# Routing one-hots: comparison and weight in one VectorE operation per token, and one plain fp32 product per token

## What was changed

Before, VectorE compares four tokens at a time for the second key, then multiplies the result by the high and by the low part of the weight, and TensorE adds two fp32r products. After, one tensor_scalar per token compares with the key and multiplies by the unsplit weight, and TensorE does one plain fp32 product. The split of the weights ahead of the stage is gone.

```diff
-            act.activation(chwh[:, :], chT[:, 2, :], ACT.Copy).then_inc(chw_hi, 1)
...
-            dve.wait_ge(chw_hi, 1)
-            lo(chwl[:, :], chT[:, 2, :], chwh[:, :]).then_inc(chw_set, 1)
-            dve.wait_ge(chw_set, 1)
...
             def one_hots(g, s):
                 if not isinstance(g, int) or g >= 2:
                     dve.wait_ge(r_done, g - 1)
-                toks = bass.ds(4 * g, 4)
-                key = iota[:, :].unsqueeze(1).to_broadcast([P, 4, P])
-                dve.tensor_tensor(oneJe[s][:, :, :], key, chT[:, 1, toks].unsqueeze(2).to_broadcast([P, 4, P]),
-                                  ALU.is_equal).then_inc(tk_chain, 1)
-                dve.tensor_tensor(oneI[s][:, :, :], key, chT[:, 0, toks].unsqueeze(2).to_broadcast([P, 4, P]), ALU.is_equal)
-                dve.wait_ge(tk_chain, TB * LINKS + g + 1)
-                dve.tensor_tensor(oneJh[s][:, :, :], oneJe[s][:, :, :],
-                                  chwh[:, toks].bitcast(fp32).unsqueeze(2).to_broadcast([P, 4, P]), ALU.mult)
-                dve.tensor_tensor(oneJl[s][:, :, :], oneJe[s][:, :, :],
-                                  chwl[:, toks].bitcast(fp32).unsqueeze(2).to_broadcast([P, 4, P]), ALU.mult).then_inc(one_set, 1)
+                for t in range(4):
+                    at = bass.ds(4 * g + t, 1)
+                    dve.tensor_scalar(oneJ[s][:, t, :], iota[:, :], chT[:, 1, at], chT[:, 2, at], ALU.is_equal, ALU.mult)
+                dve.tensor_tensor(oneI[s][:, :, :], iota[:, :].unsqueeze(1).to_broadcast([P, 4, P]),
+                                  chT[:, 0, bass.ds(4 * g, 4)].unsqueeze(2).to_broadcast([P, 4, P]),
+                                  ALU.is_equal).then_inc(one_set, 1)
...
-                    pe.matmul(o, oneJh[s][:, t, :], oneI[s][:, t, :], start=True, stop=False)
-                    mm = pe.matmul(o, oneJl[s][:, t, :], oneI[s][:, t, :], start=False, stop=True)
+                    mm = pe.matmul(o, oneJ[s][:, t, :], oneI[s][:, t, :], start=True, stop=True)
```

More of the change, by code:

```diff
@@ L252, in layer_kernel @@
         dots, scoef = sb("dots", 206, [P, SLOTS]), sb("scoef", 206.5, [P, SLOTS])
[L254 to L258, removed]
+        oneJ = [sb(f"oneJ{s}", 40 + 2 * s, [P, 4, P]) for s in range(2)]
+        oneI = [sb(f"oneI{s}", 44 + 2 * s, [P, 4, P]) for s in range(2)]
         RT = 64
@@ L337, in layer_kernel @@
         pq_hi, sc_done, sc_set = sem("pq_hi"), sem("sc_done"), sem("sc_set")
-        tk_chain, iota_in, tk_diff, tk_exp, tk_chosen, ch_turned, ch_set, chw_hi, chw_set = (
-            sem(n) for n in ("tk_chain", "iota_in", "tk_diff", "tk_exp", "tk_chosen", "ch_turned", "ch_set", "chw_hi", "chw_set"))
+        tk_chain, iota_in, tk_diff, tk_exp, tk_chosen, ch_turned, ch_set = (
+            sem(n) for n in ("tk_chain", "iota_in", "tk_diff", "tk_exp", "tk_chosen", "ch_turned", "ch_set"))
         one_set, r_done, r_set = sem("one_set"), sem("r_done"), sem("r_set")
```

## What the kernel has to compute

```python
idx = jnp.take_along_axis(cand_i, pos, axis=-1)      # i1 * N_KEYS + i2
w = jax.nn.softmax(top_s, axis=-1)
def one(args):
    hb, ib, wb = args
    a = jnp.einsum('td,thkd->thk', hb, u[ib], preferred_element_type=jnp.float32)
    coef = (wb * jax.nn.gelu(a, approximate=False)).astype(v.dtype)
    return jnp.einsum('thk,thkd->td', coef, v[ib])
```

## Baseline

| what | before |
|---|---|
| median of 3 runs | 4911.32 us (4906.25 to 4913.47) |
| span of the profiled execution | 4908.6 us |
| routing stage, first to last group | about 2531 to 2867 us |
| TensorE matmul busy in that stage | 327.04 of 336.00 us, granted clock 0.99 |
| VectorE busy in that stage | 327.36 us |
| ScalarE, GpSimd busy in that stage | 200.20, 163.68 us |
| VectorE L1651, L1653, L1655, L1657, 128x512, x96 each | mean 1168, 931, 770, 861 ns |
| VectorE L1365 tensor_scalar, 128x768, two operands | mean 621 ns |
| VectorE L1359 tensor_scalar, 128x1 | mean 154 ns |
| TensorE L2235, L2236, 128 columns, fp32r, x384 each | median 276, 275 ns |
| TensorE L2288, 512 columns, plain fp32, 4 in the program | recorded as 8, median 590 ns |

### Profiler output for the unedited kernel

One profiled execution on the slowest core, in us unless ns is written; L12 is line 12 of the kernel. 1 busy time (PEld: TensorE's weight loads), 2 busy tenths in 40 slices (PEclk: granted clock), 3 DMA queues, 4 the chain that ended last, 5 costly groups with the idle time before them and its releaser, 6 DMA issues.

```text
span 4908.6 us, 61497 instructions
## 1 busy us (share of the span) xinstructions
PE 4529.0 (92%) x23115; PEld 3858.2 (79%) x23115; DVE 2830.0 (58%) x3097; ACT 1645.8 (34%) x1746; POOL 1578.3 (32%) x643
## 2 busy tenths in 40 slices
PE   7899998999989999599999998999997999999997
PEld 2587777777767877488999998999995777777776
DVE  1234665545436653657789944444444677787777
ACT  0322232333331121224446543444442233332232
POOL 0002332000002310223544557887782233323320
PEclk9899999999989999699999999999998999999998
DMA  8325664000015652453336677777776999989885
GB/s 283 100 77 174 181 184 142 16 30 30 32 39 156 187 173 66 137 167 108 117 110 151 167 225 282 292 292 286 291 282 228 358 335 336 333 330 337 340 331 177
DMA packets 652126, 967.09 MB, mean 197 GB/s; under 512 B 122203, under 2 KB 520595, under 8 KB 599571
## 3 DMA queue, kind: packets, MB, share of 16 engines
q1 hardware_dynamic: 610979, 680.35, 42.0%
q0 software_dynamic: 40928, 285.23, 15.6%
q10 hardware_dynamic: 144, 0.52, 0.0%
HBM read 896.82 MB, written 69.21 MB: 197 GB/s over the span
## 4 chain that ended last, share of the span: by engine, by line
PE 55%; DMA 14%; DVE 11%; issue 10%; POOL 5%; ACT 4%; SPq 1%; DVEq 0%; ACTq 0%; POOLq 0%
PE pp L114 16%; PE pp L116 15%; PE pp L115 15%; DMA gel<-gelu_scratch 11%; POOL pTul L698 4%; DVE acc L1686 3%; PE pp L2175 3%; DVE vDl L1407 3%; DMA wm<-in_w_mod_dram 1%; PE pp L1806 1%; DVE mred L1287 1%; PE pp L1964 1%; PE pp L2236 1%; PE pp L2235 1%; ACT wh L776 1%
## 5 line engine op out<-in xcount | busy, mean ns | idle before, releaser
L698 POOL TENSOR_TENSOR pTul<-pT,pTuh 128x1024 fp32r<-128x1024 f32 x256 | 743.0, 2902 | 508.6 <-ACT pTuh L1056 494.7
L114 PE MATMUL pp<-h2h,pTuh 128*128 128x384 f32 x2048 | 733.0, 358 | 18.5 <-POOL pTul L698 17.5
L114 PE MATMUL pp<-vDh,coh 128*128 128x512 f32 x1536 | 617.7, 402 | 94.3 <-DVE col L1407 93.7
L116 PE MATMUL pp<-h2h,pTul 128*128 128x384 f32 x2048 | 691.7, 338 | 0.0
L115 PE MATMUL pp<-h2l,pTuh 128*128 128x384 f32 x2048 | 690.1, 337 | 0.0
L1673 DVE SCALAR_TENSOR_TENSOR ring<-ring,h2tok 128x2048 f32<-128x2048 f32 x128 | 347.8, 2720 | 490.0 <-DMA ring<-in_peer_u_dram,sidx 489.5
L115 PE MATMUL pp<-vDl,coh 128*128 128x512 f32 x1536 | 610.9, 398 | 0.0
L116 PE MATMUL pp<-vDh,col 128*128 128x512 f32 x1536 | 610.1, 397 | 0.0
L674 POOL TENSOR_TENSOR mbuf<-mbuf,silu 128x2048 f32<-128x2048 f32 x64 | 261.1, 4080 | 1003.4 <-DMA mbuf<-in_w_mod_dram 1002.7
L712 POOL DMA_INDIRECT ring<-in_peer_v_dram,sidx x128 | 319.1, 2493 | 771.0 <-DVE acc L1686 752.9
L1126 ACT ACTIVATE vDh<-vraw 128x2048 fp32r<-128x2048 f32 x128 | 245.3, 1917 | 668.4 <-PE pp L116 409.8
(11 more groups left out here) (343 smaller groups left out, 8849.3 us busy)
## 6 DMA issues: line engine op xcount, KB each, us to landing
pu<-in_peer_u_dram SPq DMA_DIRECT2D x128, 1024.0 KB, 6.8
vraw<-in_peer_v_dram SPq DMA_DIRECT2D x128, 1024.0 KB
mbuf<-in_w_mod_dram SPq DMA_DIRECT2D x64, 1024.0 KB, 5.7
wraw<-in_w_in_dram SPq DMA_DIRECT2D x48, 1024.0 KB, 8.3
wt<-route_scratch SPq DMA_DIRECT2D x128, 384.0 KB
gel<-gelu_scratch SPq DMA_DIRECT2D x128, 384.0 KB
wm<-in_w_mod_dram SPq DMA_DIRECT2D x16, 2048.0 KB, 8.4
gelu_scratch<-act_g SPq DMA_DIRECT2D x128, 192.0 KB
```

Of the source, the lines that this page charges most:

```text
L114: pe.matmul(out, lh, rh, start=first, stop=False)
L116: return pe.matmul(out, ll, rh, start=False, stop=last)
L698: pool.tensor_tensor(pTul[:, c, :], pT[:, c, :], pTuh[:, c, :].bitcast(fp32), ALU.subtract).then_inc(u_lo, 1)
```

## Forecast, written ahead of the run

The prediction took TensorE to bound the routing stage, with VectorE costing only TensorE's waits. With 11 us saved and 6 us lost, 5 us net, it forecast 4906 us, range 4893 to 4918.

## On the chip

New time over old: 0.9972, so close to no change.

| what | before | after |
|---|---|---|
| median, same chip runs | 4914.62 us | 4899.59 us |
| ratio of the times, 95% interval | | 0.9972 (0.9964 to 0.9979) |
| span of the profiled execution | 4908.6 us | 4901.3 us |

The kernel is 0.28% faster. By the interval (0.0021 to 0.0036 of 4914.6 us) that is a gain of 10 to 18 us. The two profiled executions differ by 7.3 us, and the stretches that the change does not touch differ by about as much between them: the last transpose of `chosen`, ahead of all changed work, starts at 2524.4 us in one and at 2517.9 in the other, and what follows the last routing group takes 2041.7 and 2050.7 us. The change is therefore read in its own stretch.

What follows compares the result with a forecast made beforehand.

Steps and rivals of the forecast that it cites:

- "Same": Whole kernel: the case that its time stays about the same, chance 0.60, against faster 0.30 and slower 0.10.
- 11 saved and 6 lost: Routing stage and the split ahead: 11 us saved in TensorE's waits, 6 us lost on its products, 5 us net.
- TensorE is full and all its work lies on the path: Routing stage: TensorE is the bound, busy 327.0 of 336.0 us; VectorE costs the path only TensorE's waits, 11.8 us.
- GpSimd has slack and moves nothing: Routing stage: GpSimd, like ScalarE, has slack and does not change the time; no size given.
- 10 to 11.8 us saved by VectorE's relief: Routing stage: VectorE's shorter operations and the dropped split remove TensorE's waits for one-hots, saving 10 to 11.8 us.
- nearly all of the waits go: Routing stage: nearly all of TensorE's 11.8 us in nine waits should go, including 3.1 us in the first.
- 6 us lost on TensorE: Routing products: eight plain fp32 halves cost 0.01 to 0.11 us more per group, 1 to 10 us, taken as 6.
- VectorE's own 1.3 to 1.7 us per group: Routing stage: VectorE's one 512-element and four 128-element operations take 1.3 to 1.7 us per group.
- strongest rival: Routing products: fp32 halves overlap badly at about 0.14 us, 26 us lost against 11 saved, 4926 us; no separate chance.

## Review

### Why the prediction was right in the time and short in the gain

The main cause of the measured gain is VectorE's lighter work per group of four tokens in the routing stage, the 336 us in which the weights of the chosen experts are made into a dense matrix. VectorE had needed 7.0 us for two groups where TensorE needed 6.8, so TensorE waited for VectorE's one-hots eight times for about 1.1 us, and once for 3.1 us at the start. With VectorE's side of the change alone, and two fp32r products per token as before, the stage fell from 335.7 to 322.7 us and the kernel to 0.9968 of its time before (0.9955 to 0.9982). With TensorE's side alone, one plain fp32 product per token behind VectorE's old operations, the stage stayed at 336.1 us.

- **The time: 4906 us predicted, 4899.59 us measured,** inside the range of 4893 to 4918. "Same" had the highest chance, 0.60, and a ratio of 0.9972 is within 2% of 1, so the likeliest case came. The gain was forecast as 5 us, from 11 saved and 6 lost, and measured as 15.0 us by the medians (10 to 18 by the interval). Both terms erred to the same side, and the traces locate 15.1 saved and 5.0 lost. The time came closer than the gain, since the kernel before ran at 4914.62 us beside the changed one and the forecast had started from 4911.32.
- **That TensorE is full and all its work lies on the path was half of it.** With one fp32r product per token in place of the plain fp32 one, the changed kernel's stage fell by 48 us, so TensorE does bound the changed kernel. Before the change VectorE set the average pace: 0.05 us more of TensorE time per group left the stage at its length. Two engines were busy for 327 of 336 us, and the prediction took the fuller one's waits as a small remainder.
- **That GpSimd has slack and moves nothing was wrong for the kernel before.** Each of GpSimd's 47 subtractions in the stage held one VectorE operation for up to 2.2 us. With half of that subtraction in the kernel before, and VectorE's operations as they were, TensorE's eight later waits vanished and the stage fell by 11.3 us. So VectorE was late by its own work and by GpSimd's stall together, 4.8 and 2.2 of the 7.0 us, and less of either is enough to end the later waits.
- **The 10 to 11.8 us saved by VectorE's relief are the term that was mis-sized.** It measured 15.1 us. The prediction used the idle time that TensorE's nine waits show, 11.8 us. From the starts of the groups, the eight later delays cost 11.3 us where the waits put 8.7 us down to them. A wait is counted from the modelled end of the last matmul, but the path loses the distance between starts: a group that waited 0.96 us started 4.51 us after the one before, 1.12 us late, and the one after it lost another 0.1.
- **That nearly all of the waits go missed a rest of the first one and another gain behind it.** Of 3.1 us 1.0 stayed, since the first comparison met GpSimd's subtraction and took 2.43 us. The stretch ahead of the first product fell by 2.2 us. On top, TensorE had run at a mean granted clock of 0.72 for 6 us after the 3.1 us of idle time, and no longer does: the first two groups start 1.6 us closer together. So 11.3 + 2.2 + 1.6 = 15.1 us. The clock was no term of the prediction.
- **The 6 us lost on TensorE, from 0.01 to 0.11 us more per group, were right.** A plain product is recorded as two halves, and they start 0.111 us apart (eight take 1.05 us; less one length of 0.275, over 7). A group costs 0.05 us more, 5.0 us over 95 distances. The Trainium skill, page "FP8 and Floating Point Precision", section "TensorE Precision Notes", puts a true fp32 product at four passes through the array. The trace agrees at 512 columns: a half takes 0.43 us there, and two passes of 512 columns at 2.4 GHz are 0.43 us if a column goes in per cycle, an estimate to which fp32r products of 384 columns, 0.17 us apart, come close.
- **VectorE's own 1.3 to 1.7 us per group were right.** The four short operations start 0.26 us apart and the long one takes 0.60 to the next start, 1.63 us. GpSimd's stall comes on top and no longer matters, since VectorE now waits 66 us for TensorE.
- **The strongest rival, halves of a plain product at 0.14 us and a loss of 15 us, did not occur:** 0.111 us was measured.

The sum of the located parts is 15.1 - 5.0 = 10.1 us, at the low edge of the measured 10 to 18 us. What the median holds beyond it, 4 to 5 us, is not located: single executions differ by several microseconds in stretches that the change leaves alone, and no profile shows a further effect.

### What to carry to other kernels

Where two engines are each busy for over 97% of a stage, ask for each one what its own pace would be, with the stalls that a third engine puts on it, and compare the paces; here the slower one gave the stage's length, though it showed only as a few short waits of the other. Take the cost of a wait from the distances between starts, not from the idle time alone. Moving arithmetic from a split pair to one full-precision product can leave TensorE's cost as it was, so look for the gain where operands are prepared, and if reduced precision is enough, use one fp32r product: it was worth 48 us here, with the low part of the weights left out.

### What the runs showed of the hardware that was not expected

- The stall between VectorE and GpSimd goes both ways. GpSimd's subtraction over 1024 elements took 3.48 us on average in the stage of before, 2.40 after, with the same operands; single ones in before took up to 5.3 us.
- A short tensor_scalar over 128 elements, with its two scalars from SBUF, stalls nearly as long as a tensor_tensor over 512: 2.43 us beside GpSimd's 2.50 us, against 0.336 us alone. VectorE's operations became shorter, and the number of stalls stayed at one for each of GpSimd's instructions.
- Idle time of 3.1 us on TensorE was followed by half clock for over 3 us. This was so in the kernel before and in both runs that kept the split of the weights: a mean granted clock of 0.72 over the first 6 us, and first distances of 5.08, 5.13 and 5.10 us. Idle time of 1.0 us in the three others was followed by a granted clock of 1.00, with first distances of 3.53, 3.52 and 3.05 us.
- With a new weight tile for each product, an fp32r product of 128 columns starts 0.111 us after the one before, one of 256 columns after 0.12 us, one of 384 after 0.17 us: below 256 columns fewer columns bring next to nothing.
